# Expert rows stored at their token and choice by an indirect DMA, and a last stage that fetches straight tiles

## What was changed

An expert block's rows are no longer stored in slot order. The table now holds, for each slot, twice the token plus the choice plus one; a slot that no token fills has a zero there. From it come sid_y, the row of the new array y (a row of two choices for each token) to which the slot's result belongs, and sid, the token to gather, which is sid_y shifted right by one. Unfilled slots get rows of a spare tile at the end of y, and gather from a spare tile of xn2 that is filled with zeros once. The 32 stores of zeros into y_slots are gone. GpSimd's queue stores each block by an indirect DMA at the rows sid_y, and stores twice into the spare tile ahead of the first gather. In the last stage SyncE fetches tiles of y, 1 MB each, straight; the sums, powers and squares have a column for each tile, so that a square waits for the sum and the square ahead of it, no longer for a power. The gain is loaded behind the first eight tiles. TensorE's down matmuls also wait for the copy of the half two blocks back.

```diff
@@ -294,16 +292,12 @@
                 sp.dma_start(w_in[:, :, pos:pos + hi - lo], w_rows[:, :, lo:hi]).then_inc(w_loaded[i], 16)
                 pos += hi - lo
             sp.wait_ge(consts, 1)
+            for spare in (t["xn2"][TILES],):
+                sp.dma_start(spare, zeros[:, :].unsqueeze(1).to_broadcast([P, D_MODEL // P, P])).then_inc(zeros_stored, 16)
             sp.wait_ge(xn_ready, 1)
             sp.dma_start(x_in[:, :], at(t["x"], 0)).then_inc(x_loaded, 16)
 
             def mix(c, par):
-                if not is_last(c):
-
-
-                    for k in range(ZERO_BLOCKS // TILES):
-                        sp.dma_start(at(t["y_slots"], c * (ZERO_BLOCKS // TILES) + (FULL_BLOCKS + k)),
-                                     zeros[:, :].unsqueeze(1).to_broadcast([P, D_MODEL // P, P])).then_inc(zeros_stored, 16)
                 if not (isinstance(c, int) and c + 2 >= CHUNKS):
                     sp.wait_ge(xn_ready, c + 2)
                     sp.dma_start(x_in[:, :], at(t["x"], c + 1)).then_inc(x_loaded, 16)
@@ -324,7 +318,7 @@
 
             chunk_program(sp, mix, before_last)
             sp.wait_ge(yT_stored, 16 * CHUNKS)
-            sp.wait_ge(zeros_stored, 16 * ZERO_BLOCKS)
+            sp.wait_ge(zeros_stored, 16)
 
 
         @block.gpsimd
...
@@ -1167,7 +1161,7 @@
                 for name, pattern, base, partition in (("iota_e", [[1, N_EXPERTS]], -N_EXPERTS, 0),
                                                        ("iota_g", [[1, N_GROUPS]], -N_GROUPS, 0),
                                                        ("iota_b", [[1, NB]], 0, 0), ("iota_p", [[1, P]], 0, 0),
-                                                       ("tok", [[P, TILES]], 0, 1)):
+                                                       ("row", [[0, 1]], 0, 1), ("tok0", [[2 * P, TILES]], 1, 2), ("tok1", [[2 * P, TILES]], 2, 2), ("spare", [[0, 1]], 2 * SEQ + 1, 1)):
                     width = pattern[0][1]
                     link(pool.iota(iota_i[:, 0:width], pattern=pattern, base=base, channel_multiplier=partition))
                     link(pool.tensor_copy(c[name][:, :], iota_i[:, 0:width]))
...
-        blk_hot = place(nc, y_start, [("blk_hot", TOP_K * NT * NB, F32R)])["blk_hot"].rearrange("p (i b) -> p i b", b=NB)
         sid = sb("sid", [P, NB + XG], I32)
+        unused = slotv[:, 0:NB // E, :].rearrange("p i e -> p (i e)")
+        sid_y = sb("sid_y", [P, NB], I32)
         cur = [sb(f"cur{r}", [P, 1], I32) for r in range(XG)]
+        cur_y = [sb(f"cur_y{p}", [P, 1], I32) for p in range(2)]
         fsq, gf = xg_all[:, 0, :], xg_all[:, 1, :]
-        fss, fms, frs = sb("fss", [P, 1]), sb("fms", [P, 1]), sb("frs", [P, 2])
+        fss, fms, frs = slotv[:, 2, 0:NT], slotv[:, 3, 0:NT], slotv[:, 4, 0:NT]
         bank = c["bank"]
 
         w_loaded = [sem(f"expert_loaded{i}") for i in range(SLOTS)]
         count_ready, tab_ready, tab_T = sem("count_ready"), sem("tab_ready"), sem("tab_T")
...
@@ -1421,12 +1416,20 @@
                     e = j * SLOTS + s
                     done = sp.value_load(free_i[0:1, bass.ds(e, 1)], min_val=0, max_val=BLOCKS)
                     sp.wait_ge(d_ready, done + 1)
+                    sp.wait_ge(w_loaded[s], j * 48 + 1)
                     load(e, s)
+            sp.wait_ge(y_done, 1)
+            for i in range(RING):
+                sp.dma_start(sums[:, i, :], t["y"][i]).then_inc(got[i], 16)
             sp.wait_ge(xg_done, 1)
             sp.dma_start(gf, t["final_norm_g"].partition_broadcast(P)).then_inc(gf_loaded, 16)
             for i in range(NT):
+                r = i % RING
                 sp.wait_ge(o_ready, i + 1)
-                sp.dma_start(t["out"][i], sums[:, i % RING, 0:D_MODEL]).then_inc(o_stored[i % RING], 16)
+                sp.dma_start(t["out"][i], sums[:, r, 0:D_MODEL]).then_inc(o_stored[r], 16)
+                if i >= 2 and i - 2 + RING < NT:
+                    sp.wait_ge(o_stored[(i - 2) % RING], 16)
+                    sp.dma_start(sums[:, (i - 2) % RING, :], t["y"][i - 2 + RING]).then_inc(got[(i - 2) % RING], 16)
             for r in range(RING):
                 sp.wait_ge(o_stored[r], 16 * (NT // RING))
 
@@ -1444,46 +1447,50 @@
                 pool.indirect_dma_start(xg_all[:, r, :], None, rows,
                                         bass.IndirectOffsetOnAxis(ap=cur[r][:, 0:1], axis=0)).then_inc(xg_loaded[r], 16)
 
+            y_rows = t["y"].rearrange("i p (k c) -> (i p k) c", k=TOP_K)
+            pool.iota(cur_y[0][:, :], pattern=[[0, 1]], base=2 * SEQ, channel_multiplier=1).then_inc(pool_seq, 1)
+            pool.wait_ge(pool_seq, 1)
+            pool.sem_clear(pool_seq)
+            pool.wait_ge(hot_ready, 1)
+            for p in range(2):
+
+                pool.indirect_dma_start(y_rows, bass.IndirectOffsetOnAxis(ap=cur_y[0][:, 0:1], axis=0),
+                                        pos_hot[:, 0:KT, :].rearrange("p i q -> p (i q)").bitcast(F32), None).then_inc(yb_free[p], 16)
+                pool.wait_ge(yb_free[p], 16)
+
             pool.wait_ge(sid_ready, 1)
             for r in range(XG):
                 gather(r, r)
 
             def body(b, j, q):
+                p = (1 + q) % 2
                 pool.wait_ge(xt_ready, b)
                 gather(b + (XG - 1), ring(j, q, XG - 1)[0])
 
+                pool.wait_ge(ya_out, b)
+                pool.wait_ge(yb_out, b + 1)
+                pool.wait_ge(yb_free[p], (j * 2 + (1 + q) // 2) * 16 + 16)
+                pool.tensor_tensor(cur_y[1 - p][:, :], sid_y[:, bass.ds(b - 1, 1)], c["zero_i"][:, :],
+                                   ALU.add).then_inc(pool_seq, 1)
+                pool.wait_ge(pool_seq, 1)
+                pool.sem_clear(pool_seq)
+                pool.indirect_dma_start(y_rows, bass.IndirectOffsetOnAxis(ap=cur_y[1 - p][:, 0:1], axis=0), yb[1 - p],
+                                        None).then_inc(yb_free[1 - p], 16)
+
             pool.wait_ge(tables, 1)
             nb = blocks(pool, body)
 
-            y_rows = t["y_slots"].rearrange("b p c -> (b p) c")
-            pool.wait_ge(d_ready, nb + 1)
             for p in range(2):
-                pool.wait_ge(yb_free[p], ((nb + (1 - p)) >> 1) * 16 + 1)
-            pool.tensor_tensor(cur[0][:, :], slot_i[0][:, 0:1], c["zero_i"][:, :], ALU.add).then_inc(pool_seq, 1)
-            pool.wait_ge(pool_seq, 1)
-            pool.sem_clear(pool_seq)
-
-            def collect(i):
-                r = i % RING
-                if i >= RING:
-                    pool.wait_ge(o_stored[r], 16 * (i // RING))
-                for k in range(TOP_K):
-                    pool.indirect_dma_start(sums[:, r, k * D_MODEL:(k + 1) * D_MODEL], None, y_rows,
-                                            bass.IndirectOffsetOnAxis(ap=slot_i[k][:, i:i + 1], axis=0)).then_inc(got[r], 16)
-
-            for i in range(RING - 2):
-                collect(i)
+                pool.wait_ge(yb_free[p], ((nb + (1 - p)) >> 1) * 16 + 16)
+            pool.sem_inc(y_done, 1)
             for r in range(XG):
                 pool.wait_ge(xg_loaded[r], ((nb + (2 * XG - 1 - r)) >> 2) * 16)
             pool.sem_inc(xg_done, 1)
             for i in range(NT):
                 pool.wait_ge(fss_ready, i + 1)
-                pool.tensor_tensor(fms[:, :], fss[:, :], c["eps_col"][:, :], ALU.add).then_inc(pool_seq, 1)
+                pool.tensor_tensor(fms[:, i:i + 1], fss[:, i:i + 1], c["eps_col"][:, :], ALU.add).then_inc(pool_seq, 1)
                 pool.wait_ge(pool_seq, i + 1)
-                wait(pool, o_ready, i - 1)
-                pool.tensor_tensor(frs[:, i % 2:i % 2 + 1], fms[:, :], c["mhalf"][:, 0:1], ALU.pow).then_inc(frs_ready, 1)
-                if i + RING - 2 < NT:
-                    collect(i + RING - 2)
+                pool.tensor_tensor(frs[:, i:i + 1], fms[:, i:i + 1], c["mhalf"][:, 0:1], ALU.pow).then_inc(frs_ready, 1)
 
 
         @block.scalar
...
@@ -1508,24 +1515,22 @@
                 nc.scalar.activation(hidT[:, :, :], bank[4][:, 0:2 * P].rearrange("p (a b) -> p a b", a=2),
                                      ACT.Copy).then_inc(hT_out, 1)
                 act.wait_ge(d_ready, b + 1)
-                act.wait_ge(yb_free[1 - p], (j * 2 + q // 2) * 16 + 1)
+                act.wait_ge(yb_free[1 - p], (j * 2 + q // 2) * 16 + 16)
                 nc.scalar.activation(yb[1 - p][:, 0:512], bank[5][:, :], ACT.Copy).then_inc(ya_out, 1)
-                act.wait_ge(yb_out, b)
-                act.wait_ge(ya_out, b)
-                act.dma_start(at(t["y_slots"], b - 1), yb[1 - p][:, :]).then_inc(yb_free[1 - p], 16)
 
             blocks(act, body)
             act.wait_ge(xg_done, 1)
             for i in range(NT):
                 act.wait_ge(sum_ready, i + 1)
-                wait(act, frs_ready, i)
+                wait(act, fss_ready, i)
                 nc.scalar.activation(fsq, sums[:, i % RING, 0:D_MODEL], ACT.Square, scale=D_MODEL ** -0.5,
```

(60 more changed lines are left out.)

## The computation

```python
def hierarchical_moe(xn, wr_g, br_g, wr_e, br_e, w_gate, w_up, w_down):
    ...
    # expert, weight: the two choices of every token; tokens are sorted by expert and
    # each expert's rows are padded to blocks of 128
    slot_tok = jnp.full((n_blocks * EXPERT_BLOCK,), n_tok, jnp.int32).at[slot].set(s_tok)
    ...
    def run_block(args):
        tok, e = args
        xb = x_pad[tok]
        hb = jax.nn.silu(xb @ w_gate[e]) * (xb @ w_up[e])
        return hb @ w_down[e]

    y_blocks = lax.map(run_block, (slot_tok.reshape(n_blocks, EXPERT_BLOCK), block_exp))
    y_slots = y_blocks.reshape(-1, dm)[slot].astype(F32)
    y = jax.ops.segment_sum(y_slots * s_w[:, None], s_tok, num_segments=n_tok)
    return y.astype(xn.dtype).reshape(bn, seq_len, dm)

def reference(...):
    ...
        h = h + hierarchical_moe(rmsnorm(h, norm2_g[l]), ...)
    return rmsnorm(h, final_norm_g)[:, N_META:]
```

## Baseline

| what | before |
|---|---|
| time, median of 3 runs | 2168.21 us (2167.36 to 2170.97) |
| span of the profiled execution | 2169.8 us |
| mean granted TensorE clock | 0.948 |
| PE busy | 1989.1 us (92%) |
| DVE busy | 938.1 us (43%) |
| ACT busy | 532.0 us (25%) |
| POOL busy | 217.4 us (10%) |
| DMA moved | 258.13 MB, mean 119 GB/s |
| stretch 2000 to 2050 us | PE busy 50.00 us, DMA share 0.35, 133 GB/s |
| stretch 2100 to 2140 us | PE 0.00 us, DVE 33.16 us, POOL 34.68 us, DMA share 0.95, 335 GB/s |

### One profiled run, no edit

One profiled execution on the slowest core, in us unless ns is written; L12 is line 12 of the kernel. 1 busy time (PEld: TensorE's weight loads), 2 busy tenths in 40 slices (PEclk: granted clock), 3 DMA queues, 4 the chain that ended last, 5 costly groups with the idle time before them and its releaser, 6 DMA issues. The chain is left out here.

```text
span 2169.8 us, 30682 instructions
## 1 busy us (share of the span) xinstructions
PE 1989.1 (92%) x10950; PEld 1512.3 (70%) x10951; DVE 938.1 (43%) x2479; ACT 532.0 (25%) x987; POOL 217.4 (10%) x328
## 2 busy tenths in 40 slices
PE   7999999999999999999999599993999999999920
PEld 6776777667776777677766478883777777777710
DVE  0455455545564555545554644445122122222247
ACT  1332233232332233223322522210111111111112
POOL 3000000000000000000000300011011011011056
PEclk9999999999999999999999699995999999999965
DMA  8011011101111011101100333327598865867266
GB/s 304 11 40 39 1 40 40 40 7 33 40 40 36 5 40 40 39 1 40 40 30 1 126 120 116 116 87 281 204 371 309 304 243 199 299 237 259 89 235 258
DMA packets 93133, 258.13 MB, mean 119 GB/s; under 512 B 10394, under 2 KB 43236, under 8 KB 80756
## 3 DMA queue, kind: packets, MB, share of 16 engines
q1 hardware_dynamic: 74324, 188.61, 24.2%
q0 software_dynamic: 11952, 43.52, 5.8%
q10 hardware_dynamic: 6768, 24.64, 2.8%
HBM read 189.64 MB, written 67.11 MB: 118 GB/s over the span
## 5 line engine op out<-in xcount | busy, mean ns | idle before, releaser
L587 PE MATMUL bank<-region,xnT 128*128 128x512 f32 (+1 forms) x1360 | 515.8, 531 | 0.0
L580 PEld LDWEIGHTS bank<-xnT,region 128*128 128x128 f32 x3264 | 381.9, 197 | 13.8 <-issue 7.7
L587 PEld LDWEIGHTS bank<-region,xnT 128*128 128x128 f32 x1360 | 232.4, 191 | 226.8 <-issue 222.1
L580 PE MATMUL bank<-xnT,region 128*128 128x128 f32 x3264 | 384.9, 280 | 3.3 <-DMA region<-w_in 3.3
L1567 PE MATMUL bank<-region 128*128 x1536 | 343.3, 382 | 5.5 <-DVE region L1696 5.5
L1567 PEld LDWEIGHTS bank<-region 128*128 128x128 f32 x1536 | 294.4, 192 | 66.4 <-issue 28.1
L1590 PE MATMUL bank<-region,hidT 128*128 x376 | 173.7, 605 | 0.0
L1704 DVE TENSOR_TENSOR hid<-silu_gate,bank 128x256 f32<-128x256 f32 x48 | 20.2, 421 | 321.5 <-ACT silu_gate L1500 321.5
L982 DVE COPY_PREDICATED aT<-lmask,bank 128x128 f32<-128x128 uint8 (+1 forms) x256 | 75.4, 355 | 186.9 <-PE bank L735 183.7
L1590 PEld LDWEIGHTS bank<-region,hidT 128*128 128x128 f32 x376 | 67.6, 189 | 70.7 <-issue 67.5
L882 DVE SCALAR_TENSOR_TENSOR conv_acc<-conv_in,vec,conv_acc 128x128 f32<-128x128 f32 x408 | 111.6, 347 | 1.2
(11 more groups left out here) (273 smaller groups left out, 2458.1 us busy)
## 6 DMA issues: line engine op xcount, KB each, us to landing
region<-w_gate SPq DMA_DIRECT2D x32, 1024.0 KB, 8.1
region<-w_up SPq DMA_DIRECT2D x32, 1024.0 KB, 10.7
region<-w_down SPq DMA_DIRECT2D x32, 1024.0 KB, 12.7
y_slots<-region ACTq DMA_DIRECT2D x47, 512.0 KB, 9.0
y_slots<-zeros SPq DMA_DIRECT2D x32, 512.0 KB, 5.5
region<-w_in SPq DMA_DIRECT2D x7, 2048.0 KB, 18.0
yT_dram<-conv_tanh SPq DMA_DIRECT2D x17, 512.0 KB, 2.8
x_in<-x SPq DMA_DIRECT2D x16, 512.0 KB, 6.2
```

Source lines behind the costliest of these rows:

```text
L580: mm = nc.tensor.matmul(dst[:, i * P:(i + 1) * P], w_in[:, k, col + i * P:col + (i + 1) * P], xnT[:, k, :], start=(k == 0), stop=(k == KT ...
L587: mm = nc.tensor.matmul(dst, xnT[:, k, :], w_in[:, k, col:col + width], start=(k == 0), stop=(k == KT - 1))
```

## Forecast, written ahead of the run

TensorE was taken to set the time up to and inside the experts' stage; the change acts on the tables and everything after the last block: +3 +15 -7.5, about +10.5 us, so 2178 us, range 2167 to 2185.

## Measured

The edit hardly moved the run time (+0.34%).

The changed kernel took 2176.92 us (median of 9 runs) against 2168.21 us before (9 runs). The ratio is 1.0034, with a 95% interval of 1.0023 to 1.0045: slower by 0.34%, or about 7 us; the medians differ by 8.7 us. One of the changed kernel's nine runs took 7234.07 us, the only slow one, and the ratio goes by the eight fast ones, 2174.79 to 2179.42 us. The profiled execution spans 2175.5 us against 2169.8.

A forecast was written before the change was run, and what follows sets the result against it.

The forecast's parts named there:

- The start of the last loop: After the last block: the gain queues behind eight 1 MB loads on SyncE, landing near 2107.5 instead of 2092.5 us, +15 us.
- The last block's store: After the last block: the store needs GpSimd's index copy and an indirect DMA, about +3 us; loads start near 2081.5.
- The shorter loop: Last loop of 16 tiles: squares no longer wait for the power, about 3.95 us a tile, 64 us in all, -7.5 us.
- The tables: Index tables ahead of the first gather: two added VectorE multiplications, three short operations replacing one, about +3 us.
- the two priming stores: On GpSimd while the index tables are built: they run meanwhile and may just outlast that; no size given.

## Review

### Why the prediction was right

**The outcome and its main cause.** The change made the kernel about 7 us slower, chiefly because the norm's gain, which VectorE needs for its first tile, is issued behind eight 1 MB loads on SyncE's queue. It landed 19.4 us after its issue, against 7.3 before. With the gain alone put ahead of the loads it landed in 4.3 us, the loop began 6.9 instead of 23.4 us behind the first issue, and the kernel took 2162.9 us where the kernel before, timed beside it, took 2171.0: ratio 0.9966 (0.9957 to 0.9976), where the change as it stands has 1.0034 (1.0023 to 1.0045). The order of one small DMA decides between faster and slower.

The prediction was 2178 us, slower. It summed three terms, the tables, the start of the last loop and the loop itself. Each had the right sign, and their errors in size partly cancel, so that the total came closer than they did:

- **The start of the last loop, forecast +15 us.** Measured +13.3 us from the last copy out of PSUM to the first VectorE pass, 30.4 us for 17.1. The mechanism is the one forecast: the gain lands behind all eight loads. The prediction allowed 26 us from the first load's issue to the gain's landing, at roughly 2.8 us for each MB. It took 23.4 us for 8.5 MB, 2.75 us each; the engines moved the 8.91 million bytes at 410 to 437 GB/s in most slices, 371 on average. So the price of a load was right, and the 26 us were too many: 8.5 MB at 2.8 us are 23.8, and nothing in the forecast accounts for the rest. The Trainium skill ("DMA: Bandwidth & Descriptors", section "Queues, rings and completion order") says that each DMA engine consumes the descriptors of a ring in order; the landing in 19.4 us behind the loads and in 4.3 us ahead of them agrees.
- **The last block's store, forecast +3 us inside that term.** It put the first load 6.1 us behind the last copy; it was issued 7.0 us behind, where the first gather had come after 4.0. What this is made of was not foreseen. The indirect store lands 3.3 us after its issue; GpSimd's signal comes late, since it first walks through the unused passes of its loop. With SyncE waiting for the store itself, the load followed the store's issue by 3.5 instead of 5.7 us.
- **The shorter loop, forecast -7.5 us.** Measured -6.7 us, 64.8 for 71.5. Three VectorE passes of 1.28 us mostly pace it now, 3.98 us a tile, but 9 of the 16 norms still wait 0.4 to 0.7 us for the power. The prediction gave the whole gain to one cause, that a square no longer waits for the power of the tile ahead. With that wait put back alone the loop took 68.7 us: 3.9 us are its share. The remaining 2.8 go with the gathers: in the kernel before a tile took 4.53 us while GpSimd issued them, and 4.24 after the last of them.
- **The tables, forecast +3 us.** Mis-sized: from the first pass over a one-hot table of blocks to the first gather it was 17.8 us instead of 16.0 (1489.65 to 1507.48, 1492.46 to 1508.45), +1.8. The two new multiplications cost 1.23 us each, but the passes that build the other one-hot matrix lost their second scalar and fell from 8.3 to about 6.4 us in all, which was left out of the forecast. The index was ready 1.1 us later than before, and the two priming stores, which the prediction said might just outlast it, ended 0.8 us after that.
- **Not in the sum, +1.4 us.** From VectorE's last pass to the end of the span it takes 7.2 us in the changed kernel and its three variants, and 5.8 us in both traces without the change. The last stores land 2.6 us after their issue in both, so the difference lies behind the landing. Why is open.

The measured terms add up to 1.8 + 13.3 - 6.7 + 1.4 = +9.8 us, against +8.7 between the medians and about 7 by the ratio; the rest is not accounted for. The two profiles differ by only 5.7 us, since the changed kernel's profiled execution was 4.1 us ahead in code that both share: 2.8 us ahead at the first table pass, and it ran the blocks, from the first gather to the last copy, 1.3 us faster. Some of that goes with the TensorE clock. Between 1262 and 1270 us, where the router phase begins, the trace before shows a granted clock of 0.79 (between the levels of 2.4 and 1.2 GHz), the trace after 1.00, and the lead there grows from 0.1 to 1.7 us; from 1527 to 1540 it is 0.87 against 1.00. The remaining 1.1 us ahead of the tables was not traced to anything. Such leads come and go between executions: the last copy ended anywhere from 2072.6 to 2077.4 us in the four kernels whose code up to there is that of the change, and the last block's store was issued at 2075.52 us in the kernel before and at 2069.96 in its variant with the gain moved, 5.6 us apart with the same code up to there. So one profile's span is no evidence on a change of 7 us; distances within the changed stage are.

**What the prediction did not see.** It took the 17.1 us wait for the gain in the kernel before as the start that counts. GpSimd stood close behind it: with the gain moved ahead of the gathers in the old kernel, the loop started 5.7 us earlier and took 4.1 us longer, mostly since the first power stood behind twelve gather issues; only 1.5 us came of it in the trace, and the ratio of 0.9991 (0.9980 to 1.0002) leaves even that open. The changed kernel has no gathers at that place, and its gain waits for 8 MB, so there the same small move is worth about 15 us.

### What to carry to other kernels

When a stage's loads become few and large, look for the small operand that the first instruction needs, and issue it ahead of them: here 0.5 MB behind 8 MB on the same queue waited for all of it. Before pricing a wait in a trace, ask what the other engines did meanwhile; a wait that another engine's queue of work covers gives little back when it is removed, 1.5 of 5.7 us here, and the same move was worth 15 us once that work was gone. Where a loop with unused passes ends in a signal, let the waiter wait on the transfer itself, which gave 2.2 us here by the traces; the times alone don't separate it from nothing.

### What the runs showed of the hardware

- In the kernel before, issuing a gather costs GpSimd about 0.94 us while VectorE waits, but up to 2.0 us when it begins within one of VectorE's 1.28 us passes (2098.50 to 2100.50, in passes from 2098.34 and 2099.55). The second gather of the same tile, begun 0.06 us ahead of a pass, takes 0.94 us again (2100.80, pass from 2100.86).
- GpSimd's operations on one column, the addition and the power, take 0.19 us and 0.55 us alone, and up to 1.24 and 1.60 us beside VectorE's two-input passes. The addition ends with the pass (2157.61 to 2158.85 in the kernel before, VectorE's pass ending at 2158.80), the power 0.4 us behind one (2160.53 for 2160.12). The Trainium skill ("GPSIMD Engine Reference", section "8. Key points") says that GpSimd shares its memory interfaces with VectorE and contends with instructions that have two inputs there; these rows agree. When the square had to wait for the power, a tile's 4.24 us were square, addition and power in turn: 1.15, 1.24 and 1.60 us and the gaps between them.
- The same indirect store took 3.3 us to land behind the last block, with no weights loading, and 9.6 us at the median of all 47, most of them issued while weights loaded.
